# A hybrid encoder trunk on one core: the order of splits, copies and loads at the seams between FFN stages

## The diff under test

- Slots: the pair of FFN0B and FFN1B gets four slots of its own, 14 to 17, which `place` puts in the 16 KB below the others. FFN0B's units swap halves (`FLIP`), and the out packs move with them.
- Loads (SP): the pair is loaded before the first unit weights at seams 1 and 3; the key weights after out pack 5 in place of 8 (and one out pack later in some places); unit 1's and 2's loads are regrouped.
- GLU: step k now makes its own product input, square, product_lo, and in odd steps t_sums, t_hi and t_lo. Of t_sums the first instruction becomes `t_first`, made in the even step.
- Key projection: column tiles alternate for each input tile. The sums by tokens use bank 6 there too, behind a wait for s_cs_hi, and the wait for the rstd copy ahead of unit 2 goes.
- First units: on ACT the copies of unit 1 and splits (1,4), (2,3) go ahead of the root; its table is loaded by a separate instruction earlier; `spread` moves from the end of unit 1 to behind product 1 of unit 2; VectorE and ACT get units 1 and 2 written out. POOL waits for t_lo of the last tile before sum1 of unit 2, and sum3 of unit 1 goes behind sum4 of unit 2.
- Part ends: split 4 of the last unit goes ahead of out packs 1 and 2, out pack 3 behind all of the unit; `up_second` goes ahead of out pack 2. In the out products pack j+2 in place of j+3 is split in step j (in second parts behind the step's tiles).
- POOL's rope angles wait for out pack 0 of FFN0B's first part. At the tail two of eight final tiles, not five, go before add_half(1).

```diff
-PAIR_SLOTS = (10, 12)
+PAIR_SLOTS = ((14, 16), (10, 12), (14, 16))
+def place(a):
+    return a + 4 if a < SLOTS else a - SLOTS
...
-                SPLIT += [("out", s, part, 0), ("out", s, part, 1), ("out", s, part, 2), ("unit", s, u, 4), ("out", s, part, 3)]
+                SPLIT += [("out", s, part, 0), ("unit", s, u, 4), ("out", s, part, 1), ("out", s, part, 2)]
...
-    WS = at("w_slots", [P, SLOTS, 2, 512], F32R, o_g + 80 * K)
+    WS = at("w_slots", [P, SLOTS + 4, 2, 512], F32R, o_g + 64 * K)
... SyncE, seam 1
-            sp.wait_ge(s_yp, BLOCKS)
-            load_first(FFN0B, 1)
-            sp.wait_ge(s_lo, KVD)
+            sp.wait_ge(s_y_lo, DT)
             load_pair(FFN0B, 0)
             load_pair(FFN0B, 1)
             sp.wait_ge(s_used, KVD - 2)
+            load_first(FFN0B, 1)
+            load_sum1(FFN0B, 1)
+            sp.wait_ge(s_lo, KVD - 2)
+            load_sum3(FFN0B, 1)
             load_first(FFN0B, 2)
... GpSimd, first_units
-                sum3(s, 1)
+                pool.wait_ge(s_t_lo, 4 * s + 4)
                 sum1(s, 2)
-                pool.wait_ge(s_prod, DONE["pair", s, 0])
+                if s == FFN1A:
+                    pool.wait_ge(s_prod, DONE["pair", s, 0])
                 sum2(s, 2)
                 sum4(s, 2)
+                sum3(s, 1)
... ScalarE, first_units
                 unit_hi(s, 2, 2)
                 copy_first(s, 1)
+                unit_hi(s, 1, 4)
+                unit_hi(s, 2, 3)
+                copy_first_and_sixth(s, 1)
                 root_by_tokens(n)
                 nc.scalar.preload_act_table(ACT.Silu)
-                unit_hi(s, 1, 4)
-                unit_hi(s, 2, 3)
+                copy_fifth(s, 2)
+                unit_hi(s, 3, 1)
                 act.wait_ge(s_spread, s + 1)
...
+                copy_first(s, 2)
                 silu(s, 0)
-                copy_first_and_sixth(s, 1)
+                unit_hi(s, 3, 2)
                 unit_g_hi(s, 0)
... ScalarE, glu
-                if k >= 1:
-                    product_input(FFN0B, k - 1)
-                    square(N_IN0B, k - 1)
-                if k >= 3 and k % 2 == 1:
-                    t_hi(FFN0B, k // 2 - 1)
+                act.wait_ge(s_x, X_BASE[GLU] + k + 1)
+                product_input(FFN0B, k)
+                square(N_IN0B, k)
+                if k % 2 == 1:
+                    t_hi(FFN0B, k // 2)
... VectorE, glu
-                if k >= 1:
-                    product_lo(FFN0B, k - 1)
-                if k >= 2 and k % 2 == 0:
-                    t_sums(FFN0B, k // 2 - 1)
-                if k >= 3 and k % 2 == 1:
-                    t_lo(FFN0B, k // 2 - 1)
+                dve.wait_ge(s_x, X_BASE[GLU] + k + 1)
+                if k % 2 == 0:
+                    product_lo(FFN0B, k)
+                    t_first(FFN0B, k // 2)
+                else:
+                    t_sums(FFN0B, k // 2)
+                    if k == DT - 1:
+                        slots_lo("unit", FFN0B, 1, 1)
+                    product_lo(FFN0B, k)
+                    t_lo(FFN0B, k // 2)
... VectorE, last_unit
                 up_second(s, u - 1)
+                slots_lo("unit", s, u, 4)
                 slots_lo("out", s, part, 1)
-                slots_lo("out", s, part, 2)
-                slots_lo("unit", s, u, 4)
                 gate_up(s, u - 1)
                 gate_sum(s, u)
                 unit_g_lo(s, u - 1)
                 gate_scale(s, u)
-                slots_lo("out", s, part, 3)
                 up_second(s, u)
+                slots_lo("out", s, part, 2)
... VectorE, tail
-            for k in range(5):
+            for k in range(2):
                 final(0, k)
             add_half(1)
... TensorE
-            for q in range(2):
-                pack(KVD + q)
-                for k in range(DT):
-                    if q == 0:
-                        pe.wait_ge(s_h_lo, H_BASE[KVD] + k + 1)
+            for k in range(DT):
+                pe.wait_ge(s_h_lo, H_BASE[KVD] + k + 1)
+                for q in range(2):
+                    if k == 0:
+                        pack(KVD + q)
                     last = three(BK[6 + q][:], *tile(KVD + q, k), KVH[:, k, 0, :], KVH[:, k, 1, :], k == 0)
```

More of the change, by code:

```diff
@@ L167, in split_at @@
     if key[0] == "pair":
-        return PAIR_SLOTS[key[2]], 2
+        return PAIR_SLOTS[key[1]][key[2]], 2
     if key[0] == "out":
@@ L171, in split_at @@
     first, n = SPLITS[key[3]]
-    return unit_slot(key[2], first), n
+    return unit_slot(key[1], key[2], first), n
 LOADS = []
@@ L184, in load_slot @@
 def load_slot(key):
-    return unit_slot(*key[2:]) if key[0] == "unit" else split_at(key)[0]
+    return unit_slot(*key[1:]) if key[0] == "unit" else split_at(key)[0]
 LOADED = {}
@@ L786, in _ @@
             load_sum1(FFN1A, 2)
+            sp.wait_ge(s_prod, DONE["pair", FFN1A, 1])
+            load_sum3(FFN1A, 2)
             second_pair_and_on(FFN1A)
+            sp.wait_ge(s_prod, DONE["out", FFN1A, 1, 3])
+            load_out(FFN1A, 1, 9)
             sp.wait_ge(s_prod, DONE["out", FFN1A, 1, 6])
@@ L1488, in _ @@
             glu(DT - 1)
-            act.wait_ge(s_x, X_BASE[GLU] + DT)
-            product_input(FFN0B, DT - 1)
-            square(N_IN0B, DT - 1)
-            unit_hi(FFN0B, 1, 2)
-            t_hi(FFN0B, 3)
             unit_hi(FFN0B, 1, 3)
-            first_units(FFN0B, N_IN0B, BK[6])
-            for o in range(4, HALF):
+            nc.scalar.preload_act_table(ACT.Sqrt)
+            first_units(FFN0B, N_IN0B)
+            for o in range(3, HALF):
                 pack_hi("out", FFN0B, 0, o)
@@ L1538, in _ @@
             swap_halves(SQ[:, 1, :], BK[7]).then_inc(s_cs_hi, 1)
-            first_units(FFN1A, N_KV, BK[3])
-            for o in range(4, 8):
+            first_units(FFN1A, N_KV)
+            for o in range(3, 8):
                 pack_hi("out", FFN1A, 0, o)
@@ L2047, in first_units @@
                 slots_lo("unit", s, 2, 3)
+                gate_sum(s, 1)
+                slots_lo("unit", s, 3, 1)
                 gate_scale(s, 0)
+                up_second(s, 1)
+                slots_lo("unit", s, 3, 2)
                 gate_up(s, 0)
-                units(s, 2, 9)
+                slots_lo("unit", s, 3, 3)
+                unit_g_lo(s, 0)
+                slots_lo("unit", s, 2, 4)
+                gate_scale(s, 1)
+                gate_up(s, 1)
+                units(s, 3, 9)
                 last_unit(s, 0)
@@ L2156, in _ @@
             for j in range(1, HALF):
-                if j + 3 < HALF:
-                    slots_lo("out", FFN0B, 1, j + 3)
-                elif j == HALF - 2:
-                    split(KVD, -AHEAD)
-                elif j == HALF - 1:
-                    split(KVD, 1 - AHEAD)
-                    slots_lo("pair", FFN1A, 0)
                 for d in out_tiles(j):
@@ L2167, in _ @@
                         kv_and_product_lo(d - 1)
+                if j + 2 < HALF:
+                    slots_lo("out", FFN0B, 1, j + 2)
+                else:
+                    split(KVD, j - 9 - AHEAD)
             kv_and_product_lo(DT - 2)
@@ L2170, in _ @@
             kv_and_product_lo(DT - 1)
-            for k in range(4, DT):
-                product_lo(FFN1A, k)
-                if k == 5:
-                    t_sums(FFN1A, 2)
+            slots_lo("pair", FFN1A, 0)
+            product_lo(FFN1A, 4)
+            t_first(FFN1A, 2)
+            t_sums(FFN1A, 2)
+            product_lo(FFN1A, 5)
             slots_lo("pair", FFN1A, 1)
+            t_lo(FFN1A, 2)
+            product_lo(FFN1A, 6)
+            t_first(FFN1A, 3)
             t_sums(FFN1A, 3)
-            t_lo(FFN1A, 2)
+            product_lo(FFN1A, 7)
             slots_lo("unit", FFN1A, 1, 1)
@@ L2216, in _ @@
                         h_lo(d - 1, G_DQ, H, H_BASE[DQ])
+                if j + 2 < HALF:
+                    slots_lo("out", FFN1A, 1, j + 2)
+                else:
+                    split(DQ, j - 9 - AHEAD)
             h_lo(DT - 2, G_DQ, H, H_BASE[DQ])
@@ L2321, in _ @@
                     product_lo(FFN1B, d - 1)
+                if d >= 1 and d % 2 == 1:
+                    t_first(FFN1B, d // 2)
                 if d >= 2 and d % 2 == 0:
@@ L2728, in _ @@
             plain_pair(FFN0B)
-            sums_by_tokens(N_IN0B, BK[6])
+            sums_by_tokens(N_IN0B)
             pe.wait_ge(s_glu, DT)
             pe.wait_ge(s_t_lo, 4)
-            unit(FFN0B, 1, BK[6])
-            for u in range(2, 11):
+            for u in range(1, 11):
                 unit(FFN0B, u)
@@ L2893, in _ @@
             plain_pair(FFN1B)
-            sums_by_tokens(N_IN1B, BK[6])
+            sums_by_tokens(N_IN1B)
             pe.wait_ge(s_t_lo, 12)
-            unit(FFN1B, 1, BK[6])
-            for u in range(2, 11):
+            for u in range(1, 11):
                 unit(FFN1B, u)
```

237 lines of the change are left out of this document (121 added, 116 removed).

## The computation

```python
for l in range(DEPTH):                       # DEPTH = 2
    x = x + 0.5 * swiglu(rms_norm(x, g[0]), ffn_w_in[l, 0], ffn_w_out[l, 0])
    h = rms_norm(x, g[1])
    x = x + (s5_mixer(h, ...) if l < N_A else mla_attention(h, cos, sin, k_shared, v_shared, ...))
    x = x + 0.5 * swiglu(rms_norm(x, g[2]), ffn_w_in[l, 1], ffn_w_out[l, 1])
    if l == 0:
        k_shared, v_shared = shared_kv(x, cos, sin, kv_in_norm, w_dkv, kv_latent_norm, w_ukv)
return rms_norm(x, final_norm)

def swiglu(h, w_in, w_out):                  # D_FF = 2816 = 22 tiles of 128
    gu = h @ w_in
    return (silu(gu[..., :D_FF]) * gu[..., D_FF:]) @ w_out
```

## The kernel as it stood

| | |
|---|---|
| three timed runs | 1778.65, 1779.38 (median), 1780.81 us |
| the profiled execution | 1781.4 us, its span 1779.6 us |
| mean granted TensorE clock | 0.989 |
| busy: TensorE, VectorE, ACT, POOL | 97%, 72%, 45%, 41% |
| DMA | 256.8 MB, mean 144 GB/s |

### One profiled run, no edit

How to read it: one execution, slowest core, us unless ns; L and a number is a source line. 1 busy time by engine, 2 the same in 40 slices (tenths; PEclk the granted TensorE clock), 3 DMA queues, 4 the chain that set the end, 5 groups by cost and what they waited for, 6 DMA issues and landing times.

```text
span 1779.6 us, 27059 instructions
## 1 busy us (share of the span) xinstructions
PE 1718.1 (97%) x10875; PEld 1508.5 (85%) x10875; DVE 1284.6 (72%) x1427; ACT 809.3 (45%) x1248; POOL 721.1 (41%) x528
## 2 busy tenths in 40 slices
PE   9999999998997999999989999999999899999998
PEld 6888887877887988998879989998877699889986
DVE  7878898648577874896679857874874788648853
ACT  6342233347345542554355523543574465325542
POOL 8997273025034652551145305731200356027501
PEclk9999999999998999999999999999999899999999
DMA  6364556698324543564335534652410245435541
GB/s 201 119 172 130 172 152 173 208 314 277 121 78 126 177 142 101 178 180 140 94 96 181 176 107 139 192 161 71 142 36 24 78 150 183 130 125 178 167 127 57
DMA packets 116268, 256.84 MB, mean 144 GB/s; under 512 B 26064, under 2 KB 36432, under 8 KB 115120
## 3 DMA queue, kind: packets, MB, share of 16 engines
q1 hardware_dynamic: 105088, 239.41, 43.3%
q0 software_dynamic: 2592, 13.51, 2.3%
q10 hardware_dynamic: 8464, 2.20, 0.5%
HBM read 232.01 MB, written 23.07 MB: 143 GB/s over the span
## 4 chain that ended last, share of the span: by engine, by line
PE 78%; DVE 10%; ACT 4%; DMA 4%; issue 3%; SPq 1%; POOL 0%; DVEq 0%; ACTq 0%; POOLq 0%
PE bank L2388 25%; PE bank L2389 25%; PE bank L2390 25%; DVE w_slots L1956 2%; DMA w_slots_raw<-wout 1%; DVE w_split L1717 1%; PE bank L2853 1%; DVE h_products L1965 1%; DMA w_slots_raw<-wunit 1%; PE bank L2832 1%; ACT w_slots L1341 1%; DVE g_split L1731 0%; DMA s_y<-u_and_y 0%; ACT w_split L1136 0%; DMA x_res<-xT 0%
## 5 line engine op out<-in xcount | busy, mean ns | idle before, releaser
L1956 DVE TENSOR_TENSOR w_slots<-w_slots_raw,w_slots 128x1024 fp32r<-128x1024 f32 (+1 forms) x324 | 450.9, 1423 | 169.6 <-ACT w_slots L1341 123.1
L2388 PE MATMUL bank<-h_products,w_slots 128*128 128x256 f32 (+1 forms) x1812 | 522.9, 289 | 32.9 <-DVE x_res L2315 8.4
L2389 PE MATMUL bank<-h_products,w_slots 128*128 128x256 f32 (+1 forms) x1812 | 519.7, 287 | 0.0
L2390 PE MATMUL bank<-h_products,w_slots 128*128 128x256 f32 (+1 forms) x1812 | 519.5, 287 | 0.0
L2388 PEld LDWEIGHTS bank<-h_products,w_slots 128*128 128x128 f32 x1812 | 349.1, 193 | 42.9 <-issue 14.1
L1341 ACT ACTIVATE w_slots<-w_slots_raw 128x1024 fp32r<-128x1024 f32 (+1 forms) x324 | 300.2, 966 | 158.1 <-DMA w_slots_raw<-wout 118.8
L2389 PEld LDWEIGHTS bank<-h_products,w_slots 128*128 128x128 f32 x1812 | 349.2, 193 | 2.1
L2390 PEld LDWEIGHTS bank<-h_products,w_slots 128*128 128x128 f32 x1812 | 349.1, 193 | 2.1
L1717 DVE TENSOR_TENSOR w_split<-w_raw,w_split 128x1024 fp32r<-128x1024 f32 x98 | 163.5, 1677 | 96.3 <-ACT w_split L1136 95.6
L2388 PE MATMUL bank<-g_tiles,w_slots 128*128 128x512 f32 (+1 forms) x539 | 208.2, 386 | 0.0
L2389 PE MATMUL bank<-g_tiles,w_slots 128*128 128x512 f32 (+1 forms) x539 | 207.6, 385 | 0.0
(11 more groups left out here) (362 smaller groups left out, 2800.4 us busy)
## 6 DMA issues: line engine op xcount, KB each, us to landing
w_slots_raw<-wunit SPq DMA_DIRECT2D x189, 512.0 KB, 3.8
w_raw<-wstream SPq DMA_DIRECT2D x98, 512.0 KB, 4.0
w_slots_raw<-wout SPq DMA_DIRECT2D x66, 512.0 KB, 4.1
w_slots_raw<-wunit SPq DMA_DIRECT2D x63, 256.0 KB, 4.3
op_slot<-s_ops SPq DMA_DIRECT2D x5, 2048.0 KB, 11.2
s_ops<-ops_out SPq DMA_DIRECT2D x16, 512.0 KB, 3.2
op_slot<-s_ops POOLq DMA_DIRECT2D x3, 2048.0 KB, 13.9
s_ops<-c_pow POOLq DMA_DIRECT2D x8, 512.0 KB, 5.3
```

Source lines behind the costliest of these rows:

```text
L1956: tt(slots(False, key, 1), slots(True, key, 1), slots(False, key, 0).bitcast(F32), ALU.subtract).then_inc(s_wlo, 1)
L2388: mm(bank, hi, x_hi, start=start, stop=True, skip_group_check=True)
L2389: mm(bank, hi, x_lo, start=False, stop=True, skip_group_check=True)
L2390: return mm(bank, lo, x_hi, start=False, stop=True, skip_group_check=True)
```

## Expected

TensorE, busy 97% of the span, was taken as the bound, with time to win at seams and part ends. Terms 10.0 + 7.9 + 0.8 + 1.5 + 7.8 = 28.0 us gave 1751.4 us, range 1744 to 1762.

## Timing with the edit

Faster: a run takes 1.1% less time than it did.

The changed kernel takes 1761.38 us (median; 1760.77 to 1762.74), the kernel before, on the same chip, 1780.10. The ratio is 0.9891 (95% interval 0.9877 to 0.9905): faster by 18.7 us. The forecast was 28.0. The time is inside the range, at its upper end, where rival B was put.

A forecast was written before the change was run, and what follows sets the result against it.

The forecast's parts named there:

- rival B: POOL beside VectorE: meetings bring 2 us waits and lower clock back in seams 1 and 2; 1761.7 us, chance 0.18.
- Seam 1: GLU to FFN0B, 520 to 560 us: TensorE's 7.66 us wait before unit 1 and lower clock go; 10.0 us.
- Seam 2: FFN0B through key projection to FFN1A, 885 to 935 us: key projection loses its waits; 7.9 us.
- Seam 3: Output projection to FFN1B, 1404 to 1445 us: the 8.37 us x_res wait mostly stays; 0.8 us gained.
- Part ends: Six ends of FFN halves: w_slots and bank waits go through VectorE's new order; 7.8 us, bounds 0 and 8.4.
- First units: Units after the seams, three stages: waits for gate_parts and fifth_product fall from 6.1 to 4.6 us; 1.5 us gained.
- F: Slower: spread in unit 2 delays gate_scale(0), lag lasts through units 3 to 10, TensorE waits in each; 1787 us, chance 0.03.
- C: Part ends not cured: waits shift to out packs 1 and 2, 7.8 us return; 1759.2 us, chance 0.06.
- E: Seams bound by VectorE's amount of work, not order; only part ends gain; 1774.6 to 1782 us, chance 0.03.
- D: More: seam 3's wait shrinks further and first units run clean; 35.6 us gained, 1743.8 us, chance 0.08.

The follow-up runs named there:

- e8: e3 with the key projection's column tiles one after the other again, the earlier load of its weights kept: 1744.20 us, ratio 0.9792.
- e6: e3 with TensorE's wait at seam 3 cut to six updated tiles ahead of the pair, the seventh asked for before the sums: 1746.13 us, ratio 0.9801.
- e11: e3 with the early pair start at seam 3 and ACT's product_input ahead of its square in the output projection: 1746.12 us, ratio 0.9800.
- e4: The kernel before with only the new order of the splits at part ends: 1771.25 us, ratio 0.9934.
- e3: The changed kernel with the order of before in units 1 to 3, spread ending unit 1, early root table load kept: 1746.52 us, ratio 0.9792.
- e2: The changed kernel with unit 2's last copy and unit 3's copy_fifth ahead of unit 1's silu, split (2,4) ahead of (3,3): 1756.49 us, ratio 0.9849.
- e1: The changed kernel with only copy_first_and_sixth of unit 2 moved ahead of the silu of unit 1 on ACT: 1761.59 us, ratio 0.9880.
- e9: e3 without POOL's wait for the last t_lo ahead of unit 2's sums: 1747.43 us, ratio 0.9807.
- e10: e3 with TensorE's spread alone moved from the end of unit 1 to behind product 1 of unit 2: 1756.22 us, ratio 0.9853.

## Looking back

### Why the prediction was right and wrong

**Direction and bound.** Right: nothing but order changed, the waits at seams 1 and 2 and at the part ends were real, and they went.

**Seam 1, 10.0 forecast, 10.2 measured.** Right in its steps too. VectorE's t_lo(3), which TensorE had waited for, ended at 529.97 (528.75 + 1.22), and split (1,2), the last that the forecast counted, at 531.09 (529.88 + 1.21), against a worked-out 531.5; TensorE wanted it at 533.07. Of the cover of 2.3 us 2.0 were there, though the last x_res and product_lo(7) took 1.62 and 1.79 us beside POOL's sums.

**Seam 2, 7.9 against 8.1.** Right on place and size. TensorE waited 0.17 us for pair split 1, where 0.5 was charged. The reason given was half right. I named both the alternating columns and the earlier load; e8 shows that the columns weren't needed.

**Seam 3, 0.8 against 0.4.** Right, with the wait of 8.37 still 8.34. The reason given was that VectorE's chain keeps its instructions; e6 and e11 add that relaxing TensorE's condition does not help, since the next thing it needs comes from the same queue.

**Part ends, 7.8 against 10.9 (e4: 10.8).** Right mechanism, mis-sized. The term added up idle times as the list of waits gives them. TensorE's rows around the first wait of the earlier trace rows, in the trace of before:

```profile
821.32 0.39 PE L2389 MATMUL bank<-g_tiles,w_slots 128*128 128x512 f32 x1
821.55 0.39 PE L2390 MATMUL bank<-g_tiles,w_slots 128*128 128x512 f32 x1
...
822.73 0.28 PE L2389 MATMUL bank<-h_products,w_slots 128*128 128x256 f32 x1
822.84 0.28 PE L2390 MATMUL bank<-h_products,w_slots 128*128 128x256 f32 x1
822.96 0.28 PE L2388 MATMUL bank<-h_products,w_slots 128*128 128x256 f32 x1
```

A matmul of 512 columns is followed after 0.23 us, one of 256 after 0.12. From 821.55 to 822.84 that makes 0.47; it took 1.29, so this pause cost 0.82 us where the list says 0.60. The second, from 825.88 to 827.03, cost 0.68 for a listed 0.42. That makes 1.5 us an end, and five ends gave 1.4 to 1.5 each. The first, with listed waits of 1.25 (648.52) and 1.72 us (653.98), gave 3.5. So the listed idle time is about two thirds of what such a pause costs.

**First units, +1.5 against -9.2.** This is the step that failed. The text said that rstd copy, gate_scale, silu, gate_up, unit_g, silu of unit 1 and the copies "still have to fit between the spread and unit 3", and found them 1.5 us late a stage, "adding durations". They were 4.1 to 4.4 us late. The list names no split, and how the 1.5 was made up isn't shown; the rows have four splits of units 2 and 3 among these steps, 6.4 us with waits of 2.61, 1.31 and 1.22 us ahead of three of them, and gate_scale(0) 2.1 us behind the rstd that it needs. Three of VectorE's instructions there met POOL's sums, 3.2 us together; without them the chain would be about 1 us late, if each of these microseconds passes down it. No kernel took the meetings out of after, so this share is argued. Shown is that the order of before with the spread in unit 1 has no such wait (e3), that moving copies and one split ahead gives back a third (e2), and that one copy alone gives nothing (e1). How the rest divides between the spread's place and the order isn't shown. The Trainium skill's page "SBUF — State Buffer", section "SBUF: two separate sides", tells of an exclusive lock held for a whole instruction, and with it the trace agrees: split (3,1), begun at 544.83 beside POOL's sum of 544.69 to 545.98, ended at 547.06, 1.1 us after that sum; alone such a split takes 1.21. The forecast used that for rival B, at the seams and not here. Then a wait of that length brought the lower clock, which the term did not hold at all: 6.2 us for 4.19. The bound of -3 that I gave, "each stage 1 us worse", was no bound: the place had never shown what the new chain would cost, and nothing in the rows excluded 4 us.

**Rivals.** The measured time is that of B, 1761.7, for another reason than B's. That the time lies inside the range, 0.6 us from its end, is luck: that end came from B. B's condition was a VectorE wait over 2 us in seam 1 or 2 between pair and unit 1. None came, and by e9 even the guard that I had put against it was hardly needed there. Its mechanism, meetings of the two engines, may have made much of the delay one unit further on, as said above. F put the moved spread first and had part of the cause, a late gate_scale(0), but the wrong course: it did not decide through a lag that lasts into units 4 to 10, where after shows TensorE busy for 74.00 us of the 74 from 566 to 640, but through a single wait at unit 3 of each stage. C and E fell with e4 and seam 1. D had the first units clean at +4.6, and e3 shows that this was to be had, by not moving them: 14.3 us more than -9.2 is about +5. The chances gave 0.62 to a sum whose least certain term rested on an addition of durations, and that was too much.

**The mask copies near 1250.** A loss of 1.3 us that no step had. A w_split took 2.69 us at 1247.41, beside a cast of 1.90 us on POOL at 1247.12; TensorE waited 1.3 us a little later. The likely reason is that the whole kernel runs earlier there while POOL's casts wait for a DMA, so that they now meet. No experiment took this apart.

### What to carry to other kernels

Before a step is moved later to relieve one engine, write out the in-order queue of the other engine that uses its result, with every wait in it and, for VectorE, every instruction of POOL that will run beside it, up to the first bank or buffer that TensorE asks back; a sum of undisturbed durations is only the lower end. If a wait moves to the next entry when one instruction is put ahead (e1, e6), the engine's queue lags as a whole, and order has to be changed further up. Time the parts of a bundle: this one gave 18.7 us whole and 36.2 without one of its parts.

### What the runs showed of the hardware

A wait costs TensorE more than its listed idle time: 0.48 us more for two short ones of 0.60 and 0.42 together, with no lower clock near them, and 2.0 us more for one of 4.19, with the 1.2 GHz level behind it (granted clock 0.74 from 560 to 566 us).

Waits of one length need not have the same effect on the clock. e10 has three of 2.40 us. Behind the first the clock stayed at 1.00, from 548 to 590 us. Behind the others it was 0.50, from 909 to 912 us with 13 matmuls and from 1417.6 to 1420.8 with 15. In the profiled execution of e2 waits of at most 1.7 us left it at 1.00 through the first units of all three stages. Behind the wait of 8.3 us in seam 3 it was at the lower level from 1383 to 1389 us of e3, 0.50, with 14 matmuls issued in 6 us.

A VectorE instruction that met one of POOL took 1.0 to 1.1 us more in each of three sizes: 2.23 to 2.28 in place of 1.21 for a split of 128x1024, 1.78 in place of 0.69 for 128x512, 1.48 in place of 0.48 for a 128x256 sum.
